# The second gate/up unit of a SwiGLU layer: from seven Strassen products to eight plain ones

### What is the reference?

```python
x = x + jnp.concatenate([ya, yb, yc, yd], axis=-1) @ pr['w_out']
h2 = _rms(x, pr['ln2'])
x = x + (jax.nn.silu(h2 @ pr['w_gate']) * (h2 @ pr['w_up'])) @ pr['w_down']
```

### What was edited?

Unit 1 takes eight plain products too. Each weight quadrant serves both token halves, one after the other, so four quadrants are split for eight products, and no input but 0 to 3 is read. Unit 2 is the first by Strassen's way: it takes over the special order of products (0, 5, 1, 2, 3, 4, 6) and the making of inputs 4 to 7. The counts in the waits move along. The core of the diff:

```diff
-IN_UNIT1 = (0, 5, 1, 2, 3, 4, 6)
+IN_UNIT2 = (0, 5, 1, 2, 3, 4, 6)
...
+PLAIN_UNITS = 2
+STRASSEN = 8 * PLAIN_UNITS
+PRODUCTS = 7 * U_ALL + PLAIN_UNITS
...
+PLAIN1 = ((0, 0, 0, 0, True), (0, 0, 2, 2, True), (2, 2, 0, 3, True), (2, 2, 2, 1, True),
+          (1, 3, 1, 0, False), (1, 3, 3, 2, False), (3, 1, 1, 3, False), (3, 1, 3, 1, False))
+PLAIN1_FREE = (5, 6, 8, 7)
...
 # TensorE
+            def plain_product1(i):
+                w, slot, x, bank, begins = PLAIN1[i]
+                if i == 0:
+                    pe.wait_ge(S["rstd_ready"], 3)
+                pe.wait_ge(S["lo_by_dve"], 4 + i // 2 + 1)
+                wh, wl, dst = f_hi[slot], f_lo[slot], psum_of(1, bank)
+                x_hi, x_lo = part_at(HI_AT[x]), part_at(LO_AT[x])
+                for j in range(8):
+                    for q, (w1, x1) in enumerate(((wh, x_hi), (wh, x_lo), (wl, x_hi))):
+                        m = mm(dst, w1[:, j * P:(j + 1) * P], x1[:, j, :], begins and j == 0 and q == 0,
+                               j == 7 and q == 2, skip_group_check=not begins)
+                m.then_inc(S["f_used"], 1)
...
 # ScalarE
+            plain_hi1(0)
+            plain_hi1(1)
             act.wait_ge(S["f_used"], 7)
             own.tell(fn(glu(0, 1), psum_of(0, Z), ACT.Silu), "x_taken")
-            hi_of(9)
+            plain_hi1(2)
+            plain_hi1(3)
             x_hi(4)
-
-            for s in range(8, PRODUCTS):
-                if s == 8:
-
-                    evacuate_unit(1, 0)
+            hi_of(STRASSEN)
+            act.wait_ge(S["f_used"], 13)
+            fn(glu(1, 0), psum_of(1, X), ACT.Silu)
+            act.wait_ge(S["f_used"], 14)
+            own.tell(fn(glu(1, 1), psum_of(1, Z), ACT.Silu), "x_taken")
+            hi_of(STRASSEN + 1)
+            x_hi(5)
+
+            for s in range(STRASSEN, PRODUCTS):
+                if s == STRASSEN:
+
+                    evacuate_unit(PLAIN_UNITS, 0)
                 hi_of(s + 2)
-                if s in (8, 9, 10):
-                    x_hi(s - 3)
+                if s in (STRASSEN, STRASSEN + 1):
+                    x_hi(s - STRASSEN + 6)
...
 # VectorE
             x_lo(3)
-            lo_of(8)
+            plain_lo1(0)
             x_combined(5, xq[:, B12], xq[:, B11])
+            plain_lo1(1)
             dve.wait_ge(S["x_made"], 34)
             x_combined(6, xq[:, B22], xq[:, B12])
-            dve.wait_ge(S["f_used"], 6)
+            plain_outputs(0)
+            plain_lo1(2)
+            plain_lo1(3)
+            dve.wait_ge(S["f_used"], 12)
             x_combined(4, xq[:, B22], input_of(5))
-            lo_of(9)
-            dve.wait_ge(S["f_used"], 8)
-            combine(1, 0)
-            combine(1, 1)
             x_lo(4)
-            for s in range(8, PRODUCTS):
-                if s == 8:
-                    plain_outputs()
+            lo_of(STRASSEN)
+            combine(PLAIN_UNITS, 0)
+            combine(PLAIN_UNITS, 1)
+            lo_of(STRASSEN + 1)
+            x_lo(5)
+            plain_outputs(1)
+            for s in range(STRASSEN, PRODUCTS):
                 step(s)
-                if s == 8:
-                    x_lo(5)
-                    combine(1, 2)
-                elif s == 9:
+                if s == STRASSEN:
+                    combine(PLAIN_UNITS, 2)
                     x_lo(6)
-                elif s == 10:
+                elif s == STRASSEN + 1:
                     dve.wait_ge(S["x_made"], 38)
                     x_combined(7, xq[:, B21], input_of(4))
-                elif s == 11:
+                elif s == STRASSEN + 2:
                     x_lo(7)
```

More of the change, by code:

```diff
@@ L151 @@
 LAST_C = U_ALL - UD
-PRODUCTS = 7 * U_ALL + 1
+PLAIN_UNITS = 2
+STRASSEN = 8 * PLAIN_UNITS
+PRODUCTS = 7 * U_ALL + PLAIN_UNITS
 PLACE = (0, 4, 3, 5, 1, 2, 6)
@@ L168, in order_of @@
 def order_of(u):
-    return IN_UNIT1 if u == 1 else IN_FIRST if u < UG else IN_SECOND
+    return IN_UNIT2 if u == PLAIN_UNITS else IN_FIRST if u < UG else IN_SECOND
 def start_of(u):
-    return 7 * u + (u > 0)
+    return 7 * u + min(u, PLAIN_UNITS)
 def at_step(s):
-    if s < 8:
-        return 0, s
-    u, i = divmod(s - 1, 7)
+    u, i = divmod(s - PLAIN_UNITS, 7)
     return u, order_of(u)[i] if u < U_ALL else 0
@@ L189, in split @@
 def split(s):
-    return s - 3
+    return s - 4 * PLAIN_UNITS + 1
 def slot_of(s):
@@ L198, in evac, with copied @@
 def evac(u):
-    return 5 * u - 5
+    return 5 * (u - PLAIN_UNITS)
+def copied(u):
+    return u - PLAIN_UNITS + 1
 def window_of(u):
@@ L237, in read_of @@
     t = u - UG
-    return ("banks_copied", UG - 1 + 4 * t + k) if t < UD else ("u_evac", evac(UG) + UD + 4 * (t - UD) + k)
+    return ("banks_copied", copied(UG - 1) + 4 * t + k) if t < UD else ("u_evac", evac(UG) + UD + 4 * (t - UD) + k)
 BLOCKS_AT = [4 * ((FIRST[-1] + 2 * q) % UD // 2) for q in range(4)]
@@ L622, in next_unit @@
             def next_unit(u):
-                sp.wait_ge(S["lo_by_dve"], split(step_of(u, 6)) if u else 4)
+                sp.wait_ge(S["lo_by_dve"], split(step_of(u, 6)) if u >= PLAIN_UNITS else 4 * (u + 1))
                 if u + 2 < U_ALL:
@@ L1108, in product @@
                         pe.wait_ge(S["x_taken"], v + 1)
-                    elif p < 4 and v == 0:
-                        pe.wait_ge(S["glu_ready"], 1)
+                    elif p < 4 and v < PLAIN_UNITS:
+                        pe.wait_ge(S["glu_ready"], v + 1)
                     elif p < 4:
@@ L1122, in product @@
                     elif p == 5:
-                        pe.wait_ge(S["banks_copied"], u)
+                        pe.wait_ge(S["banks_copied"], copied(u))
                     elif p == 6:
@@ L1128, in product @@
                     pe.wait_ge(S[name], value)
-                if u == 1 and p == 2:
-                    pe.wait_ge(S["rstd_ready"], 3)
                 pe.wait_ge(S["lo_by_dve"], split(s))
@@ L1133, in product @@
                 for j in range(n):
-                    if u == 1 and j % 4 == 0:
+                    if u == PLAIN_UNITS and j % 4 == 0:
                         pe.wait_ge(S["in_lo"], 2 * MADE[p] + j // 4 + 1)
@@ L1163, in _ @@
                 plain_product(i)
-            for s in range(8, PRODUCTS):
+            for i in range(8):
+                plain_product1(i)
+            for s in range(STRASSEN, PRODUCTS):
                 product(s)
@@ L1563, in plain_hi, with plain_hi1 @@
                 own.tell(fn(tiles(f_hi[w], 0), quadrant(0, w // 2, w % 2), ACT.Copy), "f_hi_done")
+            def plain_hi1(n):
+                w, slot = PLAIN1[2 * n][0:2]
+                act.wait_ge(S["f_raw1_loaded"], 32)
+                act.wait_ge(S["f_used"], PLAIN1_FREE[n])
+                own.tell(fn(tiles(f_hi[slot], 1), quadrant(1, w // 2, w % 2), ACT.Copy), "f_hi_done")
             def hi_of(s):
@@ L1570, in hi_of @@
                 if p in (1, 2, 3, 4):
-                    act.wait_ge(S["s_made"], 4 * u - 4 + {1: 2, 2: 1, 3: 3, 4: 4}[p])
+                    act.wait_ge(S["s_made"], 4 * (u - PLAIN_UNITS) + {1: 2, 2: 1, 3: 3, 4: 4}[p])
                 else:
                     act.wait_ge(S[f"f_raw{u % 2}_loaded"], 32 * (u // 2 + 1))
-                act.wait_ge(S["f_used"], {8: 5, 9: 7, 10: 6}.get(s, s - 2))
+                act.wait_ge(S["f_used"], {16: 12, 17: 10, 18: 16}.get(s, s - 2))
                 own.tell(fn(tiles(f_hi[slot_of(s)], u), source(u, p), ACT.Copy), "f_hi_done")
@@ L1589, in x_hi @@
                     if k == 5:
-                        act.wait_ge(S["f_used"], 6)
+                        act.wait_ge(S["f_used"], 12)
                     elif k == 7:
@@ L1605, in evacuate_unit @@
                     act.wait_ge(S["f_used"], step_of(u, 0) + 1)
-                    if u > 1:
+                    if u > PLAIN_UNITS:
                         act.wait_ge(S["u_evac"], evac(u - 1) + 1)
@@ L1613, in evacuate_unit @@
                     fn(glu(u, 0), psum_of(u, X), ACT.Silu)
-                if p == (4 if u == 1 else 5):
+                if p == (4 if u == PLAIN_UNITS else 5):
                     act.wait_ge(S["u_evac"], evac(u) + 4)
@@ L1673, in _ @@
             x_hi(3)
-            hi_of(8)
+            plain_hi1(0)
+            plain_hi1(1)
             act.wait_ge(S["f_used"], 7)
             own.tell(fn(glu(0, 1), psum_of(0, Z), ACT.Silu), "x_taken")
-            hi_of(9)
+            plain_hi1(2)
+            plain_hi1(3)
             x_hi(4)
-            for s in range(8, PRODUCTS):
-                if s == 8:
-                    evacuate_unit(1, 0)
+            hi_of(STRASSEN)
[8 more added lines that the diff above has]
+                    evacuate_unit(PLAIN_UNITS, 0)
                 hi_of(s + 2)
-                if s in (8, 9, 10):
-                    x_hi(s - 3)
-                if s > 9:
+                if s in (STRASSEN, STRASSEN + 1):
+                    x_hi(s - STRASSEN + 6)
+                if s > STRASSEN + 1:
                     u, p = at_step(s - 1)
@@ L2199, in combine @@
```

(33 more changed lines are left out.)

### What did one profiled run look like?

How to read it: one execution, slowest core, us unless ns; L and a number is a source line. 1 busy time by engine, 2 the same in 40 slices (tenths; PEclk the granted TensorE clock), 3 DMA queues, 4 the chain that set the end, 5 groups by cost and what they waited for, 6 DMA issues and landing times.

```text
span 2674.2 us, 45547 instructions
## 1 busy us (share of the span) xinstructions
PE 2615.7 (98%) x19267; PEld 2556.7 (96%) x19267; DVE 1692.8 (63%) x2318; ACT 1104.1 (41%) x1526; POOL 361.6 (14%) x167
## 2 busy tenths in 40 slices
PE   8999999999999999989999999999999999999998
PEld 8999999998888999989999999999999999999998
DVE  5846444422212753397777777777777766888787
ACT  5334544443334722254443434444444344333334
POOL 3443322222222433300000000000000000000000
PEclk9999999999999999999999999999999999999999
DMA  7323222222223363225454544444444474656543
GB/s 230 99 68 96 74 71 71 71 79 67 62 61 101 98 189 115 75 68 157 126 157 126 153 130 148 135 143 140 141 142 142 133 284 157 224 195 218 174 160 116
DMA packets 418500, 347.42 MB, mean 130 GB/s; under 512 B 15560, under 2 KB 395700, under 8 KB 417724
## 3 DMA queue, kind: packets, MB, share of 16 engines
q1 hardware_dynamic: 400500, 328.83, 40.8%
q10 hardware_dynamic: 17800, 15.69, 1.9%
HBM read 277.90 MB, written 66.60 MB: 129 GB/s over the span
## 4 chain that ended last, share of the span: by engine, by line
PE 53%; DVE 2%; DMA 1%; issue 1%; ACT 0%; SPq 0%; ACTq 0%; DVEq 0%
PE pair L764 52%; DMA f_raw<-in_w_down_dram 1%; DVE xq L1726 1%; DVE f_lo L1718 0%; PE pair L1159 0%; DVE gx_hi L1718 0%; DVE s_buf L1718 0%; DVE gx_lo L1718 0%; DVE gx_th L1718 0%; DVE glu_t L1718 0%; DVE acc L1718 0%; DVE gx_tl L1718 0%; ACT L1177 0%; DVE glu_lo L1718 0%; ACT f_hi L1177 0%
## 5 line engine op out<-in xcount | busy, mean ns | idle before, releaser
L764 PE MATMUL pair<-gx_lo,f_hi 128*128 128x288 f32 x2520 | 542.6, 297 | 6.2 <-DVE pre L1718 5.7
L764 PE MATMUL pair<-gx_hi,f_hi 128*128 128x288 f32 x2424 | 521.9, 296 | 3.0 <-DVE f_lo L1718 2.0
L1177 ACT ACTIVATE f_hi<-f_raw 128x1024 fp32r<-128x1024 f32 (+4 forms) x328 | 292.8, 894 | 527.0 <-PE pair L764 522.8
L764 PE MATMUL pair<-h_hi,w_hi 128*128 128x288 f32 x2208 | 488.6, 301 | 5.9 <-DVE h_lo L1718 3.5
L764 PE MATMUL pair<-h_lo,w_hi 128*128 128x288 f32 x2208 | 478.2, 296 | 0.0
L764 PE MATMUL pair<-h_hi,w_lo 128*128 128x288 f32 x2208 | 478.2, 296 | 0.0
L716 POOL TENSOR_TENSOR w_lo<-raw,w_hi 128x1024 fp32r<-128x1024 f32 x138 | 343.3, 2491 | 759.6 <-ACT w_hi L1177 759.0
L764 PEld LDWEIGHTS pair<-gx_lo,f_hi 128*128 128x128 f32 x2520 | 415.6, 188 | 6.8 <-DVE pre L1718 6.0
L764 PE MATMUL pair<-gx_lo,f_lo 128*128 128x288 f32 x1424 | 419.9, 295 | 0.0
L764 PEld LDWEIGHTS pair<-gx_hi,f_hi 128*128 128x128 f32 x2424 | 399.4, 188 | 3.7 <-DVE f_lo L1718 2.5
L764 PE MATMUL pair<-dx_hi,f_hi 128*128 128x288 f32 x1232 | 367.6, 298 | 10.5 <-DVE f_lo L1718 5.2
(11 more groups left out here) (228 smaller groups left out, 2967.0 us busy)
## 6 DMA issues: line engine op xcount, KB each, us to landing
raw<-in_w_in_dram SPq DMA_DIRECT2D x52, 1024.0 KB, 5.6
f_raw<-in_w_gate_dram SPq DMA_DIRECT2D x44, 1024.0 KB, 5.8
f_raw<-in_w_up_dram SPq DMA_DIRECT2D x44, 1024.0 KB, 9.7
glu_spill<-glu_hi SPq DMA_DIRECT2D x22, 1008.0 KB, 3.8
glu_spill<-glu_lo SPq DMA_DIRECT2D x22, 1008.0 KB, 3.8
dx_hi<-glu_spill SPq DMA_DIRECT2D x22, 1008.0 KB, 6.8
dx_lo<-glu_spill SPq DMA_DIRECT2D x22, 1008.0 KB, 8.9
f_raw<-in_w_down_dram SPq DMA_DIRECT2D x28, 640.0 KB, 6.4
```

Source lines behind the costliest of these rows:

```text
L764: return nc.tensor.matmul(out, lhsT, rhs, start=start, stop=stop, **kw)
L1177: return nc.scalar.activation(out, in_, f, **kw)
```

### What were the times without the change?

| what | value |
|---|---|
| time, median of 3 runs | 2677.28 us |
| span of the profiled execution | 2674.2 us (its kernel's runs: 2675.26 to 2677.34 us) |
| TensorE busy (PE) | 2615.7 us, 98% of the span |
| VectorE busy (DVE) | 1692.8 us, 63% |
| ScalarE busy (ACT) | 1104.1 us, 41% |
| mean granted TensorE clock | 0.994 of full |
| chain that ended last | PE 53%, DVE 2%, DMA 1% |

### What did the forecast say?

TensorE was taken to bound the kernel, except in unit 1, where VectorE does. Adding 3.1 us for the product and 18 for unit 2, less 14.5 for unit 1, gave about +6.6 us: 2684 us, range 2675 to 2690.

### Did it help?

New time over old: 1.0026, so close to no change.

| kernel | median of the runs | ratio to before (95% interval) |
|---|---|---|
| before | 2676.34 us (9 runs) | 1 |
| changed | 2683.69 us (9 runs) | 1.0026 (1.0016 to 1.0035) |

The account below looks back on a forecast made before the run.

Parts of the forecast that it names:

- The extra product: On TensorE, the change adds one product, 24 matmuls at 78 in 10 us: 3.1 us more.
- Unit 1 freed: Unit 1 was to run without a wait, four splits of 1.2 us feeding 25 us of matmuls: 14.5 us less.
- some 10 and 4: In unit 1 before the change, about 14 us counted as lost: some 10 as waits, 4 as low clock.
- Waits of about 3, 5 and 7 us in unit 2: In unit 2, products four, five and six were to wait about 3, 5 and 7 us more: 15 us of waits.
- Low clock behind the waits: In unit 2, TensorE was to lose about 3 us to low clock behind the 15 us of waits.
- The sum: Whole kernel: +3.1 for the product, +18 for unit 2, -14.5 for unit 1, about +6.6 us: 2684 us.
- The strongest way to the other side: VectorE uses the plain unit well, so unit 2 loses 9 us in place of 18: 2675 us; no separate chance given.

### Why was the prediction right?

It said 2684 us, 6.6 us slower, and the time is 2683.69 us (7.35 us slower; ratio 1.0026, interval 1.0016 to 1.0035). That the times agree to 0.3 us is partly luck: the forecast was added to 2677.28 us, and the median of nine runs before is 2676.34 us. The main cause is that the work which held unit 1, the making of inputs 4 to 7 for Strassen's products, was not removed but moved in part to unit 2, where it met the first glu pair (the combined outputs of units 0 and 1, which are split and spilled to DRAM) and ScalarE's wait for that spill: unit 2 lost 19.7 us of TensorE where unit 1 had lost 14.9 us, and one product came on top. That this is the cause is shown by undoing it: with the inputs made in VectorE's idle time and ScalarE's evacuation of product 5 put behind the weight splits, the changed kernel took 2666.6 us, 17 us less, with the extra product still in it, and its unit 2 lost 1.9 us.

- **The extra product, said to be 3.1 us.** Right. Four products done twice in the steady part of the kernel before cost 12.6 us, 3.15 us each (by the interval of that run 1.8 to 4.0).
- **Unit 1 freed, said to give back 14.5 us.** Right: 14.9 us by the matmuls missing in its windows, and the changed kernel runs unit 1 full. With the inputs hardly made, the kernel before took 12.0 us less (2664.1 us), so that work was the cause of most of unit 1's loss. How that loss divides was misread: TensorE's waits in unit 1 add up to 9.2 us (5.7, 2.0 in two, 1.0 and 0.5), which leaves 5.7 us of low clock, where the prediction has some 10 and 4. Its sum then takes 14.5 us where it had counted about 14.
- **Waits of about 3, 5 and 7 us in unit 2.** They are 3.1, 2.8 and 6.6 us, at the products that were named (the fourth, fifth and sixth); the second was set 2 us too long. VectorE idled 9.3 us until the twelfth product (said: about 9), and ScalarE waited 9.9 us for the spill. With its evacuation moved behind the splits, the last wait fell to 2.7 us and the kernel took 2680.4 us, about 3 us less than with the change alone. Two things were not seen. The spill of the low part waits on a counter that it shares with the inputs' low parts, so it was issued at 1227.19 us, behind input 7's low part, although its own had been ready at 1224.6. And ScalarE waits up to 7 us for input 7 with the glu pair's high part behind it, which is why leaving out the inputs' work alone, in the old order, gave only 7.3 us of the changed kernel's time, and making them early gave 11.2 us: the spill landed 3.8 us sooner in the second case.
- **Low clock behind the waits, said to be 3 us.** Mis-sized: 6.7 us, the 19.7 us lost less 13.0 us of waits. The granted clock was 0.83, 0.80 and 0.52 in the three windows of 10 us. The 3 us are what the one stretch of 6 us at 0.50 behind the long wait of unit 1 had cost. Here three waits of 2.8 to 6.6 us follow each other within 25 us, and behind each of them the matmuls are 240 ns apart instead of 133 ns for a while, at a granted clock of 0.50 to 0.53: for about 3.4, 3.4 and 5.3 us.
- **The sum.** +3.1 + 19.7 - 14.9 is +7.9 us; at the end of unit 2 the two traces stand 8.0 us apart, counted from the same table load shortly before unit 0, and 6.6 us at the end. Two terms were wrong in opposite directions (15 us of waits against 13.0, 3 us of low clock against 6.7), so the total came closer than its parts, which is luck.
- **The strongest way to the other side, half the waits, 2675 us.** It didn't happen with the order as written. It was within reach: by giving input 4 another place and making the inputs in the idle time, the kernel took 2672.5 us.

What stays open: the 1.4 us that the traced execution of the changed kernel makes up between the end of unit 2 and the end of the kernel. It isn't larger than what separates the two executions in front of unit 0 (2.3 us).

### What carries over to other kernels?

When a stage is slowed by work that another engine does once for it, putting a self-sufficient stage in front of it helps only as far as that work can start early: look for the buffer it has to wait for, and for what the next stage already has to do on the same engines. Follow each in-order queue to its next long wait: here one evacuation, moved from sixth to second place in its unit, stood ahead of the weight splits and waited for a spill, which cost 3.9 us of wait and about 3 us of time. And count the low clock behind every wait, not only behind the longest: here 6.7 us behind 13.0 us of waits.

### What did the runs show of the hardware?

The timeline of the changed kernel has products at both levels of the clock (start, duration), first behind the 6.6 us wait, then 10 us later:

```profile
1235.44 0.44 PE L773 MATMUL pair<-gx_lo,f_lo 128*128 128x288 f32 x1
1235.68 0.68 PE L773 MATMUL pair<-gx_lo,f_hi 128*128 128x288 f32 x2
1236.16 0.44 PE L773 MATMUL pair<-gx_lo,f_lo 128*128 128x288 f32 x1
```

```profile
1245.31 0.29 PE L773 MATMUL pair<-gx_lo,f_lo 128*128 128x288 f32 x1
1245.45 0.43 PE L773 MATMUL pair<-gx_lo,f_hi 128*128 128x288 f32 x2
1245.71 0.29 PE L773 MATMUL pair<-gx_lo,f_lo 128*128 128x288 f32 x1
```

From start to start, three matmuls of 288 columns take 0.72 us at a granted clock of about 0.5 (1.2 GHz), 240 ns each, and 0.40 us at 1.00 (2.4 GHz), 133 ns each; in the run with products done twice one cost 3.15 us over 24 matmuls, 131 ns each, which agrees with the 133 within its interval. The Trainium skill's page "TensorE: Matmul & The Clock Gate", section "Wait — 56ns, not 53.3ns?", puts the distance between back-to-back matmuls at columns over 1.2 GHz at the low level and columns over 2.4 GHz plus about 2.5 ns at the high one. For 288 columns that is an estimate of 240 ns, with which the trace agrees, and of 122.5 ns, which it does not: it is some 10 ns more here, and the measurement decides. Each matmul of this kernel has a weight load of its own (19291 of each on the page); whether that takes the 10 ns no run here shows.

The clock also fell behind waits shorter than these. In unit 1 of the kernel before TensorE stood for 0.50 us up to 1177.12 us and for 1.80 us up to 1182.37 us, and from 1183.3 to 1187.0 us its granted clock was 0.54. In the kernel before with its inputs hardly made, where the wait of 0.5 us is the only one, it stayed at 1.00.
